# Weighting and summing expert results: from VectorE to TensorE with diagonal weight matrices

### What is the reference?

```python
def decoder_layer(x, ...):
    h = rmsnorm(x, norm1_g)
    ...
    x = x + jnp.concatenate([out_a, out_b, out_c], axis=-1) @ w_out
    x = x + hier_moe(rmsnorm(x, norm2_g), w_group, w_router, w1, w3, w2)

# hier_moe: each row goes to two of 32 experts; per row t with experts e0, e1:
#   y[t] = gate0[t] * expert_e0(h[t]) + gate1[t] * expert_e1(h[t])
# after the second layer: y_prompt, y_sample = rmsnorm(x, final_g)
```

### What does the change do?

For every tile and each of its two expert results, VectorE builds a diagonal matrix of the gate weights (`weigh`, the identity times the weights) once it has finished the last expert. In `join`, TensorE multiplies each diagonal matrix with the gathered rows and accumulates both products in a bank, half a row (512 columns) per bank; VectorE adds the two banks to `x`. Between the layers, TensorE joins tiles 0 to 2 first and then tiles 3 and 4 in between the transposes of the next norm. ScalarE takes one square root of a constant before it enters a joint.

```diff
--- before.py
+++ after.py
@@ -398,6 +398,7 @@
         hidT = [hT_raw[:, 4096 + 128 * i:4096 + 128 * (i + 1)] for i in range(2)]
         rowsT = [work[:, 4096:4096 + KT * CAP], qkv_raw[:, 4096:4096 + KT * CAP]]
         got = [proj_raw[:, D * i:D * i + D] for i in range(2 * NT)]
+        weigh = [work[:, D + 128 * i:D + 128 * (i + 1)] for i in range(2 * NT)]
         w_route = qkv_raw[:, 3840:3840 + KT * 36].rearrange("p (k n) -> p k n", k=KT)
         junk1, junk2 = work[:, 0:D], qkv_raw[:, 2 * D:3 * D]
         cut = Cut(qkv_raw)
@@ -469,6 +470,7 @@
         fin_row = lasting("fin_row")
         fin_gain = lasting("fin_gain")
         got_used = lasting("got_used")
+        weigh_ready, row_joined = lasting("weigh_ready"), lasting("row_joined")
         row_squared, row_asked, row_root = lasting("row_squared"), lasting("row_asked"), lasting("row_root")
         row_step = lasting("row_step")
         class Signals:
@@ -897,6 +899,8 @@
 
             def enter(L):
 
+                if L:
+                    act.activation(s_sum[0:1, 5 + L:6 + L], ident[0:1, 0:1], ACT.Sqrt)
                 for t in range(NT + 1):
                     if t < NT:
                         if L:
@@ -1353,12 +1357,33 @@
                 base = HOME[n] * SLOT + at
                 return ring[:, base:base + k * cols].rearrange("p (k n) -> p k n", k=k)
 
+            def join(L, t):
+
+                r = ROWS[t]
+                banks = [psum[2 * (t % 2) + h] for h in range(2)]
+                if t >= 2:
+                    pe.wait_ge(got_used, (L - 1) * NT + t - 1)
+                for k in range(2):
+                    pe.wait_ge(gathered[2 * t + k], L * 16)
+                    for h in range(2):
+                        mm = pe.matmul(banks[h][0:r, :], weigh[2 * t + k][0:r, 0:r], got[2 * t + k][0:r, 512 * h:512 * h + 512],
+                                       start=k == 0, stop=k == 1)
+                        if k == 1:
+                            mm.then_inc(row_joined, 1)
+
+            def leave(L):
+
+                pe.wait_ge(of_layer[L - 1].act_drained, A0 + 2 * NE)
+                pe.wait_ge(of_layer[L - 1].vec_drained, V0 + 2 * NE)
+                pe.wait_ge(weigh_ready, L)
+
             pe.wait_ge(ident_loaded, 16)
             for L in range(DEPTH):
                 s = of_layer[L]
                 if L:
-                    pe.wait_ge(of_layer[L - 1].act_drained, A0 + 2 * NE)
-                    pe.wait_ge(of_layer[L - 1].vec_drained, V0 + 2 * NE)
+                    leave(L)
+                    for t in range(3):
+                        join(L, t)
                 for t in range(NT):
                     pe.wait_ge(s.rows_ready, t + 1)
                     r = ROWS[t]
@@ -1367,7 +1392,11 @@
                         for k in range(4):
                             mm = tr(bank[:, k * r:k * r + r], hst[t % 2][0:r, 4 * h + k::KT])
                         mm.then_inc(done, 1)
+                    if L and t + 3 < NT:
+                        join(L, t + 3)
                     if t == NT - 2:
+                        if L:
+                            pe.wait_ge(got_used, L * NT)
                         pe.wait_ge(taps_loaded, L * 32 + 32)
                         bank, done = job(("tapsT",))
                         for c in range(NCT):
@@ -1793,6 +1822,9 @@
                                                    start=j == 0, stop=j == 1)
                             mm.then_inc(s.fb_down, 1)
                     pe.wait_ge(s.fb_added, NE * NT + NT + 1)
+            leave(DEPTH)
+            for t in range(NT):
+                join(DEPTH, t)
 
         def delta_names(t):
             r, w = ROWS[t], (64 if t < NP else NS)
@@ -2114,15 +2146,11 @@
             def joined(L, t):
 
                 r = ROWS[t]
-                for k in range(2):
-                    j = 2 * t + k
-                    dve.wait_ge(gathered[j], L * 16 + 16)
-                    w = (w0, w1_)[k][0:r, place(t):place(t) + 1]
-                    ins = dve.scalar_tensor_tensor(x[0:r, t, :], got[j][0:r, :], w, x[0:r, t, :], ALU.mult, ALU.add)
-                    if k == 0:
-                        step_done(ins)
-                    else:
-                        ins.then_inc(got_used, 1)
+                for h in range(2):
+                    dve.wait_ge(row_joined, 2 * (L * NT + t) + h + 1)
+                    xs = x[0:r, t, 512 * h:512 * h + 512]
+                    ins = dve.tensor_tensor(xs, xs, psum[2 * (t % 2) + h][0:r, :], ALU.add)
+                ins.then_inc(got_used, 1)
 
             def asked_root(L, t):
 
@@ -2401,6 +2429,12 @@
                     dve.wait_ge(s.act_gated, e + 1)
                     dve.tensor_tensor(hid[e % 2], gate_act[e % 2], v_bank(V0 + 2 * e + 1)[:, 128:256], ALU.mult).then_inc(s.vec_drained, 1)
 
+                for t in range(NT):
+                    for k in range(2):
+                        w = (w0, w1_)[k][0:ROWS[t], place(t):place(t) + 1]
+                        ins = dve.tensor_scalar(weigh[2 * t + k][0:ROWS[t], 0:ROWS[t]], ident[0:ROWS[t], 0:ROWS[t]], w, None, ALU.mult)
+                ins.then_inc(weigh_ready, 1)
+
                 over = dve.value_load(idx_cnt[0:1, 0:1], min_val=0, max_val=NTOK)
                 with dve.If(over > CAP):
                     dve.sem_inc(s.fb_added, 1)
```

### Where does the old version spend its time?

How to read it: one execution, slowest core, us unless ns; L and a number is a source line. 1 busy time by engine, 2 the same in 40 slices (tenths; PEclk the granted TensorE clock), 3 DMA queues, 4 the chain that set the end, 5 groups by cost and what they waited for, 6 DMA issues and landing times. The chain is left out here.

```text
span 1735.4 us, 30247 instructions
## 1 busy us (share of the span) xinstructions
PE 1508.1 (87%) x12862; PEld 966.2 (56%) x12862; DVE 617.5 (36%) x1601; ACT 392.5 (23%) x969; POOL 147.8 (9%) x185
## 2 busy tenths in 40 slices
PE   6999988999889699888489999889997997998882
PEld 4466667777545455444244756677864554554440
DVE  3442237676213311101244322467761233111014
ACT  4212133332511111111231220333333211111112
POOL 0000000000000122222000000000000001222210
PEclk9999899997989699999789998899968997999996
DMA  8141110003893699999800411100038837999995
GB/s 307 51 157 65 65 40 2 2 2 91 282 407 124 223 379 384 385 393 400 306 19 31 163 62 63 40 3 2 20 109 333 359 124 264 385 378 385 389 389 192
DMA packets 116534, 337.39 MB, mean 194 GB/s; under 512 B 34748, under 2 KB 58684, under 8 KB 99884
## 3 DMA queue, kind: packets, MB, share of 16 engines
q1 hardware_dynamic: 95196, 298.98, 46.2%
q0 software_dynamic: 12464, 25.92, 4.4%
q10 hardware_dynamic: 8736, 10.49, 1.7%
HBM read 313.25 MB, written 37.80 MB: 202 GB/s over the span
## 5 line engine op out<-in xcount | busy, mean ns | idle before, releaser
L1463 PE MATMUL bank<-ring,hT_raw 128*128 128x384 f32 (+2 forms) x768 | 229.2, 462 | 0.0
L1463 PEld LDWEIGHTS bank<-ring,hT_raw 128*128 128x128 f32 x768 | 149.2, 195 | 77.8 <-issue 4.8
L2402 DVE TENSOR_TENSOR qkv_raw<-qkv_raw,bank 128x128 f32<-128x128 f32 x64 | 18.5, 288 | 406.1 <-ACT qkv_raw L1125 406.1
L1400 PE MATMUL bank<-hT_raw,ring 128*128 128x512 f32 x288 | 128.6, 600 | 0.0
L1633 PE MATMUL bank<-ring,hT_raw 128*128 128x512 f32 x256 | 113.6, 597 | 0.0
L861 POOL DMA_INDIRECT proj_raw<-h_rows,idx x64 | 61.0, 953 | 614.0 <-DVE idx L2057 368.4
L1726 PE MATMUL bank<-ring,work 128*64 128x256 f32 x704 | 90.4, 411 | 15.9 <-DMA ring<-in_w 14.0
L1400 PEld LDWEIGHTS bank<-hT_raw,ring 128*128 128x128 f32 x288 | 53.8, 192 | 62.1 <-issue 61.2
L1125 ACT ACTIVATE qkv_raw<-bank 128x128 f32<-128x128 f32 x64 | 17.8, 277 | 290.6 <-PE bank L1726 290.6
L1715 PEld LDWEIGHTS bank<-consts,proj_raw 64*128 64x128 f32 x512 | 61.3, 201 | 35.2 <-issue 25.1
L1715 PE MATMUL bank<-consts,proj_raw 64*128 64x64 f32 x512 | 70.1, 278 | 9.8 <-DMA proj_raw<-h_rows,idx 9.8
(11 more groups left out here) (333 smaller groups left out, 2330.6 us busy)
## 6 DMA issues: line engine op xcount, KB each, us to landing
ring<-in_w SPq DMA_DIRECT2D x64, 1024.0 KB, 18.9
ring<-in_w SPq DMA_DIRECT2D x64, 512.0 KB, 18.6
work<-in_w SPq DMA_DIRECT2D x24, 1024.0 KB, 20.0
proj_raw<-in_w SPq DMA_DIRECT2D x44, 512.0 KB, 20.8
proj_raw<-in_w SPq DMA_DIRECT2D x20, 1024.0 KB, 20.9
hT_raw<-in_w SPq DMA_DIRECT2D x20, 1024.0 KB, 19.4
ring<-in_w_in SPq DMA_DIRECT2D x10, 1536.0 KB, 18.7
qkv_raw<-in_w SPq DMA_DIRECT2D x20, 512.0 KB, 20.5
```

Source lines behind the costliest of these rows:

```text
L1400: mm = pe.matmul(bank[:, 0:SEQ], w[:, k, :], hT[:, k, 0:SEQ], start=k == 0, stop=k == KT - 1)
L1463: mm = pe.matmul(bank[0:ROWS[t], 0:w.shape[2]], hT[:, k, 128 * t:128 * t + ROWS[t]], w[:, k, :], start=k == 0, stop=k == KT - 1)
```

### What were the times without the change?

| what | value |
|---|---|
| time, median of 3 runs | 1734.64 us (1734.05 to 1738.17) |
| profiled execution, its own time | 1737.23 us |
| profiled execution, span | 1735.4 us |
| TensorE matmul busy | 1508.1 us (87%) |
| VectorE busy | 617.5 us (36%) |
| ScalarE busy | 392.5 us (23%) |
| the weighted adds, line 2121 | 20 of them, 1.28 us each |

### What was predicted before the run?

The prediction took VectorE to pace the old last joint and a gapless, cold-started TensorE the new one. It summed 3.2 us lost at the end and 3.4 between layers, less 2.4 returned, to 4.2 slower: 1739 us, range 1734 to 1746.

### Faster or slower?

Slower: a run takes 0.93% more time than it did.

The changed kernel takes 1751.95 us in the median (1748.42 to 1752.72), the kernel before 1734.81 us beside it. The ratio is 1.0093, 95% interval 1.0077 to 1.0109: slower by 17 us. In the profiled executions the span grows by 14.4 us, from 1735.4 to 1749.8 us; the profiled execution of the kernel before, 1737.23 us, lies 2.4 us above its median, which is why this is less than 17.

A forecast was written before the change was run, and what follows sets the result against it.

The forecast's parts named there:

- the forecast's 4.2 us: Whole kernel: predicted slowdown, 3.2 us at the end plus 3.4 between the layers minus 2.4 returned by a warm TensorE.
- 3.2 us lost: End of the kernel: the last scaling was to end at 1736.2 instead of 1733.0 us.
- 17.5 and 2.5: Last joint: twenty f32 products on TensorE at about 17.5 us, plus 2.5 for the first three at double time.
- the tail behind it: End, after TensorE's products: add of the last half 0.7, square 1.25, root 0.7, scaling 1.3 us.
- the returned time: Second layer's convolution stage: TensorE, already warm from the joint's products, was to give back about 2.4 us.
- The late start of the convolution: Between the layers: convolution to start near 885.0 instead of 881.6 us, 3.4 us later.
- the rate of the forecast: Joints: gathered rows were to arrive at some 1.3 us per 512 KB.
- The chance of 0.53: Whole kernel: chance given to a time within 0.3% of the kernel before.

### Why was the prediction wrong?

**The main cause was not in the sum at all: TensorE ran the unchanged second layer at a lower granted clock.** The forecast added up the two joints, the one between the layers and the one at the end, and took the rest of the second layer to be as before. That rest cost 9.5 of the 14.4 us by which the profiled span grew (5.58 in recurrence and attention, 1.78 and 2.16 in the two stretches behind), though its instructions are the same. In the first two, 7.4 us together and the largest part of what the forecast's 4.2 us missed, the granted clock is lower: 0.94 instead of 0.96, with a 17 us stretch at 0.50 where the kernel before had 0.90, and 0.67 instead of 0.71. Length times clock is equal as far as two digits show, 275.3 and 274.8 us in the one, 27.8 and 27.4 us in the other, so there the clock accounts for the loss. In the third the clock is 0.91 in both; there TensorE's wait for cached keys grew from 2.1 to 3.9 us. In the three kernels with products between the layers this wait was 3.0 to 3.9 us, in the five without 1.7 to 2.6; why is open.

**What the loss of clock goes with.** The loss comes with the joint between the layers: with TensorE joining there alone the median rose by 10.4 us, where the forecast had 1.0 for this joint and the profile shows 3.6 up to the end of the convolution. Its ten executions took 1735.88 to 1753.80 us, at a clock of 0.924 in the fastest and 0.916 in the slowest, with span times clock between 1601 and 1606 us in all. But the products alone do not bring the loss: with these kept, and 2.7 us of delay added on VectorE, the recurrence took 286.14 us at 0.96, and the median was 1746.62 instead of 1751.95 us (ratios to the kernel before 1.0070, 1.0050 to 1.0090, and 1.0093, 1.0077 to 1.0109). Nor does every late start bring it: additions on VectorE that made the old kernel's joint and convolution 3.4 us longer gave 1738.67 us against 1735.28, with the recurrence at 286.66 us. What separates the profiles is some tenths of a microsecond: one group of the recurrence's matmuls begins close to a fall of the clock. Where it began between 0.13 us before and 0.13 us after the fall (six kernels) the mean clock of the next 17 us was 0.90; where it began 0.32 or 0.36 us after it (the changed kernel, and the one with TensorE joining between the layers alone) it was 0.50. This is seen in eight single profiles and not tested: the two kernels made to move that group moved a later one. In one of them, the old kernel with half a microsecond of VectorE work added inside the recurrence, the profile has such a stretch at the later place, and the recurrence takes 292.78 us. The rule by which the clock falls was not found, and one thing stays open: two of three profiles with products between the layers had the long stretch in the recurrence, and one of five without.

**The end: right direction, size too small.** The forecast was 3.2 us lost; with TensorE joining only at the end the kernel took 1740.04 us against 1735.28, and in the profile of the changed kernel the last joint is 4.7 us longer. That five tiles of four f32 products of 512 columns, started at a granted clock of 0.50 (1722.50 to 1725.00 us), replace VectorE as the pacing engine was right: 20.0 us of products, where 17.5 and 2.5 were forecast. Two terms were too small. The last bank came 23.7 us after the issue of the loads instead of 23.0: the forecast's own 17.5 and 2.5 us make 20.0, but it counted 19.7 (1712.5 to 1732.2), and TensorE began 3.6 us after the issue instead of 3.3. And the tail behind it took 4.75 us (1742.62 to 1747.37) instead of 3.95: the last two tiles' scalings lie one behind the other on VectorE, 2.45 us, where one of 1.3 was counted, although the trace of the kernel before showed the same two (1730.55, 2.45 us).

**Between the layers: the returned time was not there.** The late start of the convolution was forecast at 3.4 us and came out at 3.7, which is partly luck: the last tile was joined 27.0 us after the row loads (877.79 - 850.82), 1.4 us earlier than the forecast had it (879.8 - 851.45), and from there to the convolution it took 6.9 us, as before, where the forecast had 5.2. Against it stood 2.4 us from a TensorE that would still be at full clock when the stage began. That was the author's estimate, and no run shows it: after the products TensorE waited for the last rows' norm, and from 877.0 to 887.4 us the granted clock was 0.53. The first products of the stage took 2.79 us as before, the next sixteen records 7.39 instead of 8.13 us, 0.74 us returned. The joint and the convolution cost 2.98 us instead of 1.0.

**What held.** The gathered rows did arrive at the rate of the forecast: in the kernel before, DMA moved 407 GB/s from 854.60 to 863.40 us and 411 GB/s from 1712.75 to 1721.30 us, 1.3 us per 512 KB in both. VectorE did get the cheaper work, 0.69 us per bank instead of 1.28 us per weighted add, and the early root did take the 1.28 us table load off the joints: it stands at 843.67 and 1716.07 us, ahead of the row loads at 850.82 and 1718.93, where the kernel before had it inside them, at 862.75 and 1719.45. Neither shortened the joints, since TensorE's products now set the pace: at the end they run for 20.04 us, to 1742.58, and VectorE reads the last bank at 1742.62.

The range, 1734 to 1746 us, thus allowed for errors of the joints and none for the clock of the unchanged layer, and the time, 1751.95 us, fell outside it. The chance of 0.53 for no change beyond 0.3% rested on the same omission.

### What carries over to other kernels?

An f32 product with a diagonal matrix was a dear way to scale rows here: the four products of tile 3 took TensorE 3.60 us at a clock of 1.00 (869.05 us in the changed kernel), where two weighted adds took VectorE 2.6 us. Before moving work to an idle engine, put its price at the clock it will find there (0.50 at the start of both joints here) beside the price on the engine that has it now. And in this kernel, where TensorE is busy 87% of the span, the recurrence, which was not touched, was granted 0.94 instead of 0.96: where that may happen, cut both traces at the same events, multiply length by granted clock, and time several executions before crediting or blaming the edit.

### What did the runs show of the hardware?

A stretch of 17 us at a granted clock of 0.50 with TensorE busy 16.72 of 17.00 us was not expected: by the records the engine was almost without a gap, and still the clock stayed down. A group of twelve small products (128x64) took 1.54 us in it, and 0.91 us at a clock of 1.00 in the kernel before (1174.03 us).

A second thing is unexplained. From the last load ahead of the final joint to the issue of the row loads the three kernels with products between the layers took 13.6 us (1705.33 to 1718.93 in the changed one), and the five without 14.9 to 15.5 us (1694.03 to 1709.23 in the kernel before), though the first joint was long past; why is open.
